# Mixer's short matmuls in the full 128x128 shape, and a rebuilt router chain, in a one-core hybrid attention and MoE layer

## The chip, the core and the metric

The kernel runs on one core of one Trainium2 chip. Five engines take part, each with its own instruction queue: TensorE (PE; its weight loads show as PEld), VectorE (DVE), ScalarE (ACT), GpSimd (POOL) and SyncE (SP), which only issues DMAs here. The metric is the device time of one execution in microseconds; the number compared is the median of three runs.

## The reference, cut to what matters

One layer on 256 frames and 16 meta tokens (272 keys), 1024 wide, in fp32: chunk-causal windowed attention (8 heads of 64, 2 KV heads) beside chunkwise retention (4 heads of 128), an output projection, and a top-4-of-32 MoE with a clamped SwiGLU.

```python
proj = rms_norm(h, norm_mix_g) @ w_in            # 1024 x 2816: q_a k_a v_a | q_r k_r v_r g_r
attn = headwise_rms(swa_sink_attention(q_a, k_a, v_a, ...))
ret  = group_norm(retention(q_r, k_r, v_r)) * silu(g_r)
h = h + concatenate([attn, ret]) @ w_out
xf = rms_norm(h, norm_ffn_g)
logits = xf @ router_w + router_b                # (tokens, 32)
top_vals, top_idx = top_k(logits, 4); gate_w = softmax(top_vals)
for e in range(32):
    gu = xf @ w_gate_up[e] + b_gate_up[e]        # 1024 x 2048
    gate, up = min(gu[:, :1024], 7), clip(gu[:, 1024:], -7, 7)
    y = ((up + 1) * gate * sigmoid(1.702 * gate)) @ w_down[e] + b_down[e]
    moe += combine[:, e] * y
h = h + moe
```

## The kernel before, in words

All weights stream through `ring`, 17 slots of 1 MB in SBUF. SP issues the loads in the order of use and waits for a slot to be used up (`chunk_used`, which PE raises behind the last matmul of each chunk) before it fills it again. An expert is 12 chunks: 8 of `w_gate_up`, 4 of `w_down`, so 384 chunks in all. The first 17 of them go into slots that the mixer leaves: eight where `w_in` chunks were, one (slot 11) where the first chunk of `w_out` was, four (slots 12 to 15) where the mixer's table and probabilities lay, then three of `w_out` and one free slot. After that a chunk is only loaded when an expert chunk has been used.

The mixer runs group by group, written out by hand: KV, QA, KR, QR, VR, GR are column groups of `w_in`. `project` puts tokens on the output's partitions; `project_turned` (KR, QR) puts features there. Small matmuls stand between the projection's, so that DVE and ACT can work on them meanwhile: scores beside QR (`first_scores`, `more_scores`), transposes of probabilities and the retention products beside VR (`beside_values`), values and `retain` beside GR (`beside_gates`). KV, KR and VR also need the 16 left-over (meta) tokens, which `project` does for KV and VR with four 32-column matmuls a step into bank 4 (L1046).

- `score` (L1083): one head, 64 rows of q and k, 144 or 256 keys; 16 such matmuls. DVE adds the ALiBi term to each (L746).
- `retain` (L1150 to L1152): per head and token tile one matmul over the 16 rows of the left-over tokens, then one or two over 128 rows.
- The output projection (L1244) covers token tile 0, then tile 1. DVE adds it to `h` (L829), ACT sums squares (L601), POOL takes the power, DVE normalises (L836), PE transposes (`transpose_h`, L1073), DVE takes the result times the norm's gain (L842), and `router_logits` (L1258) makes 128 x 32 logits with the tokens' features as weights.
- `choose` (L857 to L862) takes the four largest of 32 per token as a mask. Matmuls with a triangle (`tri`) and with ones give each token's rank at its expert (L1312 to L1317). `make_sel` (L891) turns ranks into a one-hot matrix and `gather` (L1325) multiplies it with the normalised tokens, which were split into three bf16 parts for this (`rest`, `low_part` on DVE, `high_part`, `middle_part` on ACT): 24 bf16 matmuls for half the features of two experts.
- Then the head (the first expert's eight gate/up chunks, L1363) and a loop over groups of four experts. In a step of the loop: a gather, `spread` (adding an expert's rows back, L1332), `add_bias` (L1356), 8 chunks of gate/up of the next expert, 4 of down (L1386) of this one.

A plain matmul of fp32 stands as two MATMUL records in the trace, a transpose and a bf16 matmul as one.

## Time and profile before

| | us |
|---|---|
| median of 3 runs (1109.54 to 1110.4) | 1109.95 |
| the profiled execution | 1109.74 |
| its span in the profile | 1107.9 |
| PE busy | 1022.7 (92%) |
| DVE busy | 284.0 (26%) |
| ACT busy | 107.8 (10%) |
| DMA moved | 425.44 MB, mean 384 GB/s |

The profile divides the span into 40 slices of 27.7 us. PE is an engine whose busy share is high nearly everywhere, since a pipelined matmul counts as busy to its modelled end. The DMA line shows the core's 16 DMA engines: they are full in the last 33 slices but the very last, and partly idle only in slices 3 to 7. The clock line shows what TensorE was granted, in tenths of full speed. A window is a stretch of the span for which the same quantities are summed.

### The profile page before, as it was taken

The numbers are of one execution on the slowest core, as the hardware profiler recorded it, in microseconds if no ns is written. First come the engines' busy times: TensorE is split into PE (matmuls) and PEld (weight loads), VectorE is DVE, ScalarE is ACT, GpSimd is POOL, SyncE is SP. The second block draws the span as 40 slices with busy tenths as digits, with TensorE's granted clock in tenths as the row PEclk, the third lists the DMA queues.
The fourth block names the chain that finished last, engine by engine and source line by source line (L and its number), as shares of the span: only waits on it lengthen the run. The fifth ranks groups of instructions, "written<-read, shape, count | busy, mean of one in ns | idle before, by whom it ended". The sixth has DMA issues, their size and how long they took to land.

```text
span 1107.9 us, 13511 instructions
## 1 busy us (share of the span) xinstructions
PE 1022.7 (92%) x5135; PEld 388.8 (35%) x5135; DVE 284.0 (26%) x620; ACT 107.8 (10%) x217; POOL 30.2 (3%) x28
## 2 busy tenths in 40 slices
PE   7999999999999999999999999999999999999987
PEld 4754445333333332332323333333322333233322
DVE  2241353332222222222122221222222221222213
ACT  2022211100000100000000000000000000000000
POOL 1510100000000000000000000000000000000000
PEclk9999998999999999999999999999999999999999
DMA  9952275999999999999999999999999999999996
GB/s 304 389 234 77 76 319 196 423 421 421 421 421 422 422 422 422 422 422 422 421 422 422 423 422 422 421 422 422 423 422 422 421 422 423 422 422 421 421 423 268
DMA packets 65031, 425.44 MB, mean 384 GB/s; under 512 B 6864, under 2 KB 7888, under 8 KB 15760
## 3 DMA queue, kind: packets, MB, share of 16 engines
q1 hardware_dynamic: 65008, 425.13, 93.4%
q8 instruction: 15, 0.25, 0.1%
q14 instruction: 8, 0.07, 0.0%
HBM read 424.06 MB, written 1.05 MB: 384 GB/s over the span
## 4 chain that ended last, share of the span: by engine, by line
PE 48%; DMA 32%; SPq 17%; issue 1%; DVE 1%; ACT 0%; POOLq 0%; DVEq 0%
DMA ring<-in_w_down 29%; PE bank L1363 19%; SPq L405 10%; PE bank L1386 7%; SPq L414 7%; PE bank L1041 5%; PE bank L1332 3%; PE bank L1065 3%; PE bank L1244 3%; PE bank L1325 2%; DMA ring<-in_w_gate_up 2%; PE bank L1356 1%; PE bank L1376 1%; PE bank L1083 1%; PE bank L1337 1%
## 5 line engine op out<-in xcount | busy, mean ns | idle before, releaser
L1363 PE MATMUL bank<-ring,area 128*64 128x512 f32 x2048 | 458.8, 596 | 13.0 <-DMA ring<-in_w_gate_up 13.0
L1386 PE MATMUL bank<-ring,area 128*64 128x512 f32 x1024 | 242.3, 601 | 51.3 <-DMA ring<-in_w_down 51.3
L1363 PEld LDWEIGHTS bank<-ring,area 128*64 128x64 f32 x2048 | 136.6, 136 | 294.3 <-issue 222.8
L952 DVE TENSOR_TENSOR h<-h,bank 128x512 f32<-128x512 f32 x128 | 81.9, 681 | 261.9 <-PE bank L1332 261.9
L1386 PEld LDWEIGHTS bank<-ring,area 128*64 128x64 f32 x1024 | 66.4, 136 | 223.7 <-issue 116.7
L938 DVE TENSOR_SCALAR area<-bank 128x512 f32<-128x512 f32 x32 | 22.1, 691 | 218.8 <-PE bank L1363 218.8
L906 DVE TENSOR_TENSOR area<-bank,table 128x512 f32<-128x512 f32 x32 | 22.1, 691 | 218.0 <-PE bank L1325 218.0
L1332 PE MATMUL bank<-area 64*128 64x512 f32 x256 | 72.0, 640 | 0.8 <-ACT area L634 0.8
L1041 PE MATMUL bank<-ring,xT 128*128 128x512 f32 (+1 forms) x128 | 56.1, 574 | 7.3 <-DMA ring<-in_w_in 6.7
L1325 PEld LDWEIGHTS bank<-area 128*128 128x128 bf16 x792 | 45.4, 99 | 27.5 <-issue 26.0
L1325 PE MATMUL bank<-area 128*128 128x128 bf16 x792 | 51.2, 222 | 1.4 <-DVE area L891 1.4
L630 ACT COPY area<-bank 128x512 f32<-128x512 f32 x32 | 18.8, 586 | 314.7 <-PE bank L1376 314.7
L626 ACT ACTIVATE area<-area 128x512 f32<-128x512 f32 x32 | 20.2, 630 | 262.8 <-DVE area L938 262.8
L634 ACT COPY area<-bank 128x512 f32<-128x512 f32 x32 | 18.8, 586 | 244.7 <-PE bank L1386 244.7
L1065 PE MATMUL bank<-xT,ring 128*128 128x272 f32 x128 | 33.5, 405 | 0.0
L1041 PEld LDWEIGHTS bank<-ring,xT 128*128 128x128 f32 x128 | 23.9, 202 | 27.2 <-issue 19.1
L1244 PE MATMUL bank<-ring,xT 128*128 128x512 f32 x64 | 28.4, 597 | 2.0 <-DVE xT L797 1.1
L1376 PEld LDWEIGHTS bank<-table,area 128*128 128x128 f32 x128 | 17.8, 209 | 26.0 <-issue 26.0
L1065 PEld LDWEIGHTS bank<-xT,ring 128*128 128x128 f32 x128 | 23.0, 189 | 7.2 <-issue 2.3
L1376 PE MATMUL bank<-table,area 128*128 128x128 f32 x128 | 23.9, 309 | 0.0
L942 DVE SCALAR_TENSOR_TENSOR area<-area 128x512 f32<-128x512 f32 x32 | 22.1, 692 | 3.3
L1332 PEld LDWEIGHTS bank<-area 64*128 64x128 f32 x256 | 19.4, 184 | 9.8 <-issue 2.9
(166 smaller groups left out, 387.2 us busy)
## 6 DMA issues: line engine op xcount, KB each, us to landing
ring<-in_w_gate_up SPq DMA_DIRECT2D x256, 1024.0 KB, 26.6
ring<-in_w_down SPq DMA_DIRECT2D x127, 1024.0 KB, 26.5
ring<-in_w_in SPq DMA_DIRECT2D x10, 1024.0 KB, 15.8
ring<-in_w_out SPq DMA_DIRECT2D x4, 1024.0 KB, 15.4
ring<-in_mixer_table SPq DMA_DIRECT2D x1, 1136.0 KB, 19.0
xT<-in_xT SPq DMA_DIRECT2D x2, 544.0 KB, 4.9
ring<-in_w_in SPq DMA_DIRECT2D x2, 512.0 KB, 5.9
h<-in_x SPq DMA_DIRECT2D x1, 1024.0 KB, 9.5
```

The lines of the kernel that those rows point to most:

```text
L405: sp.dma_start(slot(s), gu[bass.ds(e, 1), k].rearrange("e p n -> (e p) n")).then_inc(slot_full[s], 16)
L414: sp.dma_start(slot(s), dn[bass.ds(e, 1), c].rearrange("e p n -> (e p) n")).then_inc(slot_full[s], 16)
L906: V.tensor_tensor(dst, four(bank[4][:]), spread_cols(g_ffn[:, h0:h0 + 4], 4, 2 * CAP), ALU.mult).then_inc(xg_sb, 1)
L952: V.tensor_tensor(o, o, bank[b + j][:], ALU.add).then_inc(add_sb, 1)
L1041: ins = T.matmul(bank[(1, 7)[t] if g == VR else 2 * (g % 2) + t][:, 0:w], lhs, rhs, start=(k == 0), stop=(k == KT - 1))
L1065: ins = T.matmul(bank[banks[j]][:, 0:KEYS], src[:, kk * 512 + j * P:kk * 512 + (j + 1) * P], xT[:, k, :], start=(k == 0), stop=(k == KT - 1))
L1244: return T.matmul(bank[OUT_BANKS[2 * t + j]][:], xT[:, k, t * P:(t + 1) * P], out_chunk(k)[:, (k % 2) * D + j * 512:(k % 2) * D + (j + 1) ...
L1325: ins = T.matmul(bank[4][:, k * P:(k + 1) * P], xs[i][:, t, (h0 + k) * P:(h0 + k + 1) * P], sel[:, t, :], start=(i == 0 and t == 0), stop= ...
L1332: ins = T.matmul(bank[b + j][:], selT[r0:r0 + CAP, t, :], y[r0:r0 + CAP, :], start=True, stop=True)
L1363: ins = T.matmul(bank[f][CAP * j:CAP * (j + 1), :], lhs, src[:, c0:c0 + 512], start=False, stop=(k == KT - 1))
L1376: ins = T.transpose(bank[3][:, b * P:(b + 1) * P], act_o[:, 256 * jj + i:256 * jj + 256:2], ident)
L1386: ins = T.matmul(o[CAP * j:CAP * (j + 1), :], lhs, src[:, i * D + j * 512:i * D + (j + 1) * 512], start=(c == 0 and i == 0), stop=(c == 3 ...
```

## The change

In the mixer, `score` takes two heads at once: 128 rows of q (two heads) against `kz`, in which each KV head's keys stand twice, once over zeros in the lower and once in the upper 64 rows, so that the output has both heads' scores side by side (8 matmuls of 288 or 512 columns). The left-over values' columns (VR) leave `project` and run together after VR's two chunks. The left-over part of retention becomes one matmul per token tile for all four heads, against a block-diagonal `vrm` (512 columns); retention goes tile by tile instead of head by head.

In the router, `h` is transposed raw; the norm's gain is multiplied into the router's weights beforehand, and the row's 1/rms into the logits afterwards. The logits are made turned (32 experts on partitions, four feature groups beside each other), copied by DVE, and summed and turned by a matmul with `expert`. ACT normalises. Ranks of tile 0 are made before tile 1's logits. The tokens are not split: `gather` is 8 fp32 matmuls (16 records). For the first expert it goes feature block by feature block (`gather_one`, 128 columns each), between the head's chunks.

In the diff `take` and `normalise` are ACT's, `take_logits` and `take_one` DVE's, and what follows from `score` on is PE's; the last piece is the head.

```diff
-        kaT = m.take(P, KV_HEADS, KEYS)
+        kz = m.take(P, 2 * KV_HEADS, KEYS)
-        xs = [m.take(P, NT, D, dt=BF16) for _ in range(3)]
-        sel = m.take(P, NT, 2 * CAP, dt=BF16)
+        lt = m.take(P, NT, P)
+        sel = m.take(P, NT, 2 * CAP)
...
 def take(g):
-    last = S.activation(vrm, bank[4][:, 0:RD], ACT.Copy, scale=ssx2[:, 2:3])
+    act.wait_ge(vrm_zero, 1)
+    for j in range(RH):
+        js = slice(32 * j, 32 * j + 32)
+        last = S.activation(vrm[js, j, :], bank[4][js, 0:RD], ACT.Copy, scale=ssx2[js, 2:3])
...
+def normalise(t):
+    act.wait_ge(rstd_ready, POWERS - 1 + t)
+    S.activation(xr[:, t, :], h[:, t, :], ACT.Copy, scale=sso[:, t:t + 1]).then_inc(xf_ready, 1)
...
+V.tensor_tensor(wr, wr, spread_cols(g_ffn, KT, E), ALU.mult).then_inc(wr_ready, 1)
...
+def take_logits(t):
+    dve.wait_ge(logit_ps, 2 * t + 1)
+    V.tensor_copy(lt[:, t, :], bank[LOGIT_BANKS[t]][:, 0:P]).then_inc(lt_sb, 1)
+def take_one(k, b, n):
+    dve.wait_ge(head_ps, n)
+    V.tensor_scalar(xg_part(0, k), bank[b][:, 0:P], g_ffn[:, k:k + 1], None, ALU.mult).then_inc(head_sb, 1)
...
-def score(t, hd):
-    r0 = HD * (hd % 2)
-    T.matmul(bank[5 + (i + 1) % 3][:, 0:c1 - c0], qaT[r0:r0 + HD, hd // 2, t * P:(t + 1) * P],
-             kaT[r0:r0 + HD, hd // 4, c0:c1], start=True, stop=True).then_inc(score_ps, 1)
+def score(t, b):
+    T.matmul(bank[5 + i % 3][:, 0:2 * (c1 - c0)], qaT[:, b, t * P:(t + 1) * P],
+             kz[:, 2 * g:2 * g + 2, c0:c1], start=True, stop=True).then_inc(score_ps, 1)
...
+def retain_left(t):
+    T.matmul(bank[t][:], tok_q(attm, t), vrm, start=True, stop=False)
...
 project(VR, beside_values)
 project(VR, beside_values)
+project_left_values()
...
 def transpose_h(t):
-    pe.wait_ge(xf_ready, t + 1)
+    pe.wait_ge(h_ready, t + 1)
 def router_logits(t):
+        r0 = 32 * (k % 4)
-        ins = T.matmul(bank[(0, 7)[t]][:, 0:E], xT[:, k, t * P:(t + 1) * P], wr[:, k, :], start=(k == 0), stop=(k == KT - 1))
+        ins = T.matmul(b[r0:r0 + E, 0:P], wr[:, k, :], xT[:, k, t * P:(t + 1) * P], start=(k < 4), stop=(k >= 4))
...
 def gather(h0):
     for k in range(4):
-        for i in range(3):
-            for t in range(NT):
-                ins = T.matmul(bank[4][:, k * P:(k + 1) * P], xs[i][:, t, (h0 + k) * P:(h0 + k + 1) * P], sel[:, t, :],
+        for t in range(NT):
+            ins = T.matmul(bank[4][:, k * P:(k + 1) * P], xr[:, t, (h0 + k) * P:(h0 + k + 1) * P], sel[:, t, :],
...
 for k in range(KT):
-    if k == 1:
-        gather(4)
-    if k == 4:
-        pe.wait_ge(xg_sb, r * E + 2)
+    pe.wait_ge(head_sb, r * KT + (k + 1))
     pe.wait_ge(slot_full[ring_slot(k)], head_full(k, r))
     gate_up(k, slot(ring_slot(k)), xg_of(0, 0, k))
+    if k == 0:
+        pe.wait_ge(head_sb, r * KT + 2)
+    if k < KT - 2:
+        gather_one(k + 2, (4, 7)[k % 2])
+    if k == 4:
+        pe.wait_ge(gatew_ready, 2)
+        transpose_gsel()
```

At the end of the loop a next round's first two gathers (`gather_one` twice, with DVE's `take_one` between them) stand where one `gather` stood, and its `add_bias` now follows the last down chunk.

PE beside QR, at scores 6 to 8 of 16. L1065 is the projection of QR, L1083 a score of one head. Before:

```order
L1083 MATMUL bank<-area 128x144 [waits score_sb]
L1065 MATMUL bank<-xT,ring 128x272 x2
L1083 MATMUL bank<-area 128x144 [waits score_sb]
L1065 MATMUL bank<-xT,ring 128x272
L1065 MATMUL bank<-xT,ring 128x272 [waits slot_full6]
L1083 MATMUL bank<-area 128x144 [waits score_sb]
L1065 MATMUL bank<-xT,ring 128x272 x2
L1083 MATMUL bank<-area 128x144 [waits score_sb]
L1083 MATMUL bank<-area 128x256 [waits score_sb]
```

Now (L1106 is the projection, L1124 a score of two heads):

```order
L1124 MATMUL bank<-area 128x288
L1106 MATMUL bank<-xT,ring 128x272 x3
L1106 MATMUL bank<-xT,ring 128x272 [waits slot_full6]
L1124 MATMUL bank<-area 128x288 [waits score_sb]
L1106 MATMUL bank<-xT,ring 128x272 x4
L1124 MATMUL bank<-area 128x512 [waits score_sb]
L1106 MATMUL bank<-xT,ring 128x272 x4
L1124 MATMUL bank<-area 128x512 [waits score_sb]
```

There is a score after every fourth matmul of the projection instead of after every second, and it has twice the columns.

PE from the end of the output projection to tile 1's logits. L1244 is the output projection, L1073 `transpose_h`, L1258 the logits. Before:

```order
L1244 MATMUL bank<-ring,xT 128x512 [waits slot_full1] x2
L1073 MATMUL bank<-table,xr 128x128 [waits xf_ready]
L1073 MATMUL bank<-table,xr 128x128 x7
L1244 MATMUL bank<-ring,xT 128x512 [waits slot_full2] x2
L1258 MATMUL bank<-table,xT 128x32 [waits xfT_sb]
L1258 MATMUL bank<-table,xT 128x32 x3
L1258 MATMUL bank<-table,xT 128x32 [waits xfT_sb]
L1258 MATMUL bank<-table,xT 128x32 x3
L1073 MATMUL bank<-table,xr 128x128 [waits xf_ready]
L1073 MATMUL bank<-table,xr 128x128 x7
L1258 MATMUL bank<-table,xT 128x32 [waits xfT_sb]
```

Now (L1286, L1114, L1303; L1309 sums the logits, L1371 to L1373 are rank and totals of tile 0):

```order
L1114 MATMUL bank<-table,h 128x128 [waits h_ready]
L1114 MATMUL bank<-table,h 128x128 x7
L1286 MATMUL bank<-ring,xT 128x512 [waits slot_full1] x2
L1303 MATMUL bank<-xT,table 32x128 [waits xfT_sb,router_scaled]
L1303 MATMUL bank<-xT,table 32x128 x3
L1303 MATMUL bank<-xT,table 32x128 [waits xfT_sb]
L1303 MATMUL bank<-xT,table 32x128 x3
L1286 MATMUL bank<-ring,xT 128x512 [waits slot_full2] x2
L1309 MATMUL bank<-table,area 128x32 [waits lt_sb]
L1371 MATMUL bank<-mask,table 128x32 [waits mask_ready,ones_set]
L1372 MATMUL bank<-mask,ones 128x32
L1373 MATMUL bank<-mask,ones 128x32
```

The transposes of `h` moved ahead of two matmuls of the projection, the logits of tile 0 ahead of its last two, and tile 0's ranks ahead of tile 1's transposes.

DVE around the last addition to `h` (the one that waits for `chunk_used`). L836 normalises, L842 takes the transposes, L829 adds. Before:

```order
L836 TENSOR_SCALAR xr<-h,small 128x1024 [waits rstd_ready]
L829 TENSOR_TENSOR h<-h,bank 128x512 [waits out_ps]
L842 TENSOR_TENSOR xT<-bank,table 128x4x128 [waits xfT_ps,dve_chain]
L842 TENSOR_TENSOR xT<-bank,table 128x4x128 [waits xfT_ps]
L829 TENSOR_TENSOR h<-h,bank 128x512 [waits chunk_used]
L848 TENSOR_TENSOR xr<-xr,area 128x1024 [waits high_part]
L677 TENSOR_SCALAR small<-small 128x1 [waits squares_summed]
L836 TENSOR_SCALAR xr<-h,small 128x1024 [waits rstd_ready]
```

Now (L842 adds, L858 copies the turned logits, L863 to L869 is the choice for tile 0, L875 its rank, L880 its half of `sel`):

```order
L842 TENSOR_TENSOR h<-h,bank 128x512 [waits out_ps]
L858 COPY area<-bank 128x128 [waits logit_ps,dve_chain]
L863 SCALAR_TENSOR_TENSOR lx<-bank,small,table 128x32 [waits logit_ps,rstd_ready]
L865 MAX small<-lx 128x8 [waits dve_chain]
L866 COPY small<-small 128x4 [waits dve_chain]
L867 MATCH_REPLACE lrep<-small,lx 128x40 [waits dve_chain]
L868 TENSOR_SCALAR mask<-lrep 128x32 [waits dve_chain]
L869 TENSOR_SCALAR small<-small 128x1
L842 TENSOR_TENSOR h<-h,bank 128x512 [waits chunk_used]
L875 SCALAR_TENSOR_TENSOR rank<-bank,mask 128x32 [waits rank_ps,mask_ready]
L880 TENSOR_SCALAR area<-table,rank 128x64 [waits dve_chain]
```

Tile 0's whole choice now stands ahead of the addition that completes tile 1 of `h`.

## Rows read from the trace of the kernel before

**Rows 1.** The page: the span, and what DMA moved in 40 equal slices.

```profile
span 1107.9 us, 13511 instructions
...
GB/s 304 389 234 77 76 319 196 423 421 421 421 421 422 422 422 422 422 422 422 421 422 422 423 422 422 421 422 422 423 422 422 421 422 423 422 422 421 421 423 268
```

**Rows 2.** Windows: stretch, us, busy by engine (x instructions), PEclk, DMA share, GB/s.

```profile
168.00:180.80 12.80, 10.57 (x74) 8.07 (x74) 7.21 (x33) 4.52 (x6) 0.00 (x0) 0.66 0.01 2
...
186.00:1080.00 894.00, 829.82 (x4260) 283.79 (x4258) 209.42 (x429) 67.06 (x124) 0.00 (x0) 1.00 1.01 422
```

**Rows 3.** Windows of the same kind: the QR stage and the VR stage.

```profile
50.17:76.52 26.35, 25.69 (x99) 15.27 (x97) 9.72 (x23) 5.28 (x24) 9.03 (x7) 1.00 0.73 283
76.52:99.72 23.20, 23.20 (x137) 10.68 (x137) 6.23 (x17) 6.15 (x21) 0.00 (x0) 1.00 0.23 89
```

**Rows 4.** Timeline of PE, KR then QR stage: start, us, engine, line, xcount.

```profile
34.52 14.93 PE L1065 MATMUL bank<-xT,ring 128*128 128x272 f32 x64
...
61.87 0.51 PE L1083 MATMUL bank<-area 64*128 64x144 f32 x2
62.31 1.19 PE L1065 MATMUL bank<-xT,ring 128*128 128x272 f32 x4
63.43 0.70 PE L1083 MATMUL bank<-area 64*128 64x144 f32 x4
...
65.17 0.70 PE L1083 MATMUL bank<-area 64*128 64x256 f32 x2
```

**Rows 5.** Timeline of PE and ACT, leftover columns of KV, then VR end.

```profile
14.46 0.32 PE L1046 MATMUL bank<-ring,xT 128*32 128x64 f32 x8
14.71 1.13 PE L1041 MATMUL bank<-ring,xT 128*128 128x256 f32 x4
...
97.45 1.98 PE L1041 MATMUL bank<-ring,xT 128*128 128x512 f32 x4
...
99.36 0.43 PE L1046 MATMUL bank<-ring,xT 128*32 128x128 f32 x8
...
101.07 0.37 ACT L545 ACTIVATE area<-bank,small 128x128 f32<-128x128 f32 x1
```

**Rows 6.** Timeline of PE, retention of one head.

```profile
105.56 0.48 PE L1150 MATMUL bank<-area,ring 16*128 16x128 f32 x2
105.97 0.49 PE L1151 MATMUL bank<-area 128*128 128x128 f32 x2
...
107.13 0.39 PE L1152 MATMUL bank<-area 128*128 128x128 f32 x2
```

**Rows 7.** Timeline of PE, router, head of the rounds, first experts.

```profile
160.83 1.87 PE L1258 MATMUL bank<-table,xT 128*128 128x32 f32 x16
...
166.36 3.62 PE L1258 MATMUL bank<-table,xT 128*128 128x32 f32 x16 [0.64 <-DVE xT L842]
...
173.69 2.74 PE L1325 MATMUL bank<-area 128*128 128x128 bf16 x24 [1.36 <-DVE area L891]
...
177.92 1.94 PE L1363 MATMUL bank<-ring,area 128*64 128x512 f32 x8
...
181.24 12.24 PE L1363 MATMUL bank<-ring,area 128*64 128x512 f32 x56
...
196.94 7.04 PE L1363 MATMUL bank<-ring,area 128*64 128x512 f32 x32
...
222.87 7.04 PE L1363 MATMUL bank<-ring,area 128*64 128x512 f32 x32
```

**Rows 8.** Windows: TensorE between router and head, its granted clock.

```profile
168.00:177.00 9.00, 7.07 (x44) 6.39 (x43) 6.52 (x32) 3.01 (x5) 0.00 (x0) 0.52 0.00 0
```

**Rows 9.** Timeline of DVE, second addition to h, one token tile's choice.

```profile
161.03 0.69 DVE L829 TENSOR_TENSOR h<-h,bank 128x512 f32<-128x512 f32 x1 [0.80 <-PE bank L1244]
...
170.01 0.19 DVE L857 TENSOR_TENSOR lx<-bank,table 128x32 f32<-128x32 f32 x1 [0.88 <-PE bank L1258]
...
171.03 0.18 DVE L862 TENSOR_SCALAR mask<-lrep 128x32 f32<-128x32 f32 x1
```

More of the change, by code:

```diff
@@ L230, in build @@
         m.take(P, RH * (KEYS + P) - NT * 512)
-        vrm = m.take(P, RD)
         vr = m.take(P, NT, 512)
@@ new lines, in take_rank, with sel_tile @@
+            def take_rank(t):
+                dve.wait_ge(mask_ready, t + 1)
+                dve.wait_ge(rank_ps, t + 1)
+                link(V.scalar_tensor_tensor(rank[:, t, 0:E], bank[RANK_BANKS[t]][:, 0:E], 1.0, mask[:, t, :], ALU.add, ALU.mult))
+            def sel_tile(e, t):
+                for c in range(2):
+                    ins = V.tensor_scalar(sel[:, t, c * CAP:(c + 1) * CAP], iota1[:, 0:CAP], rank[:, t, bass.ds(e + c, 1)],
+                                          None, ALU.is_equal)
+                return ins
@@ L977, in _ @@
             with dve.Fori(0, rounds) as r:
[L978 to L981 removed]
+                for k in range(2, KT):
+                    take_one(k, (4, 7)[k % 2], r * KT + (k + 1))
                 make_sel(2)
@@ L1303, in _, with add_bias @@
                     ins.then_inc(chunk_used, 1)
-                    transpose_h(0)
+                    router_logits(0)
             ins.then_inc(chunk_used, 1)
-            router_logits(0)
+            sum_logits(0)
+            def add_bias(n):
+                pe.wait_ge(pick_ready, n + 1)
+                pe.wait_ge(gu_read, n + 1)
+                for f in range(2):
+                    for j in range(2):
+                        c0 = f * FF + j * 512
+                        T.matmul(bank[f][CAP * j:CAP * (j + 1), :], pick, bias[:, c0:c0 + 512], start=True, stop=False)
@@ L1327, in gather, with gather_one @@
                 ins.then_inc(xg_ps, 1)
+            def gather_one(k, b):
+                for t in range(NT):
+                    ins = T.matmul(bank[b][:, 0:P], xr[:, t, k * P:(k + 1) * P], sel[:, t, :], start=(t == 0), stop=(t == NT - 1))
+                ins.then_inc(head_ps, 1)
             def spread(t, b=6):
```

337 lines of the change are left out of this document (174 added, 163 removed).

## The prediction

> **What bounds the kernel now.** I began with the page's two lines on DMA over time: 421 to 423 GB/s from slice 8 on, and gaps in slices 3 to 7 [rows 1]. The windows sharpen this. From 186 to 1080 us DMA moves 422 GB/s without a pause, from 168 to 180.8 it moves nothing [rows 2]. A chunk of 1 MB (1,048,576 bytes) takes 2.48 us at that rate, an expert of 12 chunks 29.8. PE needs 25.9 us for an expert while it has chunks at hand: its first gate/up stretches of two neighbours start at 196.94 and 222.87 [rows 7]. So from 186 us on the time is DMA's, and a shorter time needs an earlier start of DMA's unbroken stream. It starts when PE gives back the first ring slot of the head, at 177.92 + 1.94 = 179.9 [rows 7]; DMA moves data about 1 us later. Two things set that moment: PE's time through the mixer, during which DMA only fills slots that the mixer gives up, and the router's chain of handshakes.
>
> DMA doesn't follow the first release alone. After it, the second chunk is released at 181.24 + 1.94 = 183.2, the eighth at 193.5, and the ninth only at about 198.8 (196.94 and one chunk more), since DVE's activation, `spread` and the bias lie between [rows 7]. Let a load start 1 us after its slot is free and last 2.48. The first ends at 183.3, the second starts at 184.2, and the eight from the second to the ninth run unbroken to 204.1. The ninth's own release would allow 198.8 + 1 + 2.48 = 202.3. So releases have 1.8 us to spare at the ninth chunk, and behind it DMA has a backlog. If PE is earlier by X at that point, DMA's stream gains at most 1.8 + X there, however early the first release.
>
> **Mixer: QR and scores.** The stage takes 26.35 us, PE idle 0.66 of it, at its end [rows 3]. KR, the same projection without anything between, takes 14.93 us for 64 records, that is 1.72 ns a column of a full fp32 matmul [rows 4]. A score of 144 columns takes 0.44 us from its start to the next operation and one of 256 takes 0.63, against 0.25 and 0.44 by that rate; the two projection matmuls behind one take 1.12 instead of 0.93 [rows 4]. So each turn to 64 rows and back costs about 0.19 us twice. Afterwards there are 4 x 288 + 4 x 512 = 3200 columns, as many as before, 5.5 us, and no turn. 14.9 + 5.5 = 20.4, and the wait at the end, where VR's first matmul needs DVE's last addition, doubles with two heads behind one score, to about 1.2. That is 21.6: 4.7 us saved. Bounds: 3.0 if only the turn into a score goes away, 5.3 if the end wait stays as it is.
>
> The Trainium skill, "TensorEngine Tiling (Array Packing)", section "Tiling Modes", says that changing the tiling mode drains the engine. The 0.19 us on either side of a score agree. The same page, "Overview", promises up to 2x for a contraction of 64 rows, which speaks against the full shape. The trace has one pair side by side, 64 and 64 rows, at 63.43: both scores (144 and 256 columns) take 0.70 us, as one of 256 alone does [rows 4]. If all 16 scores ran so, the full shape would give back 2.7 of the 4.7 us; 14 of them have a projection matmul beside them instead, so the sum loses 0.25 by this rule.
>
> **Mixer: VR and its left-over columns.** 23.20 us [rows 3]. Eight groups of 32-column matmuls go, 0.36 us each (99.36 to the next at 99.72), and the projection ahead of one takes 1.91 (97.45 to 99.36) where 1024 columns make 1.76 [rows 5]: 8 x 0.51 = 4.1. They return in one row: 0.25 us a group is what KV's take with 64 columns, 0.36 what VR's take now, so 2.0 to 2.9; I take 2.2, near the lower, since the turns are gone. Then a new wait. ACT's last copy of VR ends at 101.4 [rows 5], just ahead of PE's first use at 101.6. It now has four slices of `vrm` instead of one piece, at 0.3 us apiece by that row 0.9 more, and PE is made to wait about 0.6; behind the waiting PE stand GR's chunks, and nobody else. Net 1.3, between 0.3 and 2.0.
>
> **Mixer: retention.** A head takes 1.79 us (105.56 to 107.35) [rows 6], four 7.2. Each 16-row matmul and each 128-row one next to it costs 0.41, an undisturbed one 0.22 [rows 6]. Afterwards two of 512 columns (0.88 each) and twelve at 0.22, 4.4. Saved 2.8, between 2.0 and 3.2.
>
> Together the mixer gives 8.8 us, between 6 and 10.3. The output projection behind it keeps its order. Edits that I put at nothing: zeroing `kz` and `vrm` (POOL is idle), keys in four pieces on DVE and the router's weights times the gain (about 1.5 us of DVE, whose next deadline, QR's transposes, is several us off), two tiles' statistics in another order. Their cover gone, they cost at most that 1.5.
>
> **Router, on the clock of before.** Tile 0's choice moves ahead of the addition that completes `h`, which now waits for `sum_logits(0)`, and that for the projection's last matmuls. Addition at 161.03 before [rows 9]; now the sum is there at 162.0, the choice takes 1.2 (170.01 to 171.21) [rows 9], the addition ends at 164.0. Behind it wait PE's transposes and ACT's squares of tile 1. Transposes and two copies: 166.1. Logits: eight matmuls in four column groups, 0.8 us with the full clock, 1.5 with half; copy and sum 0.8 to 1.0, choice 1.2, rank 0.8 to 1.0, `sel` 0.4 (estimates from the same kinds of step in the old chain, where a small operation of DVE takes 0.2 with a handshake and a small matmul 0.3 or 0.6): ready at 170.1 to 171.2, where before it was 173.6 (PE's gather at 173.69) [rows 7]. Then two `gather_one` (0.9 or 1.8 together, against 2.74 for the gather of before), the read of the number of rounds and a first chunk: the first release comes at 173.5 with the full clock and at 176.0 with half.
>
> Which clock? The same logits take 1.87 us at 160.83 and 3.62 at 166.36 [rows 7], and the granted clock between 168 and 177 is 0.52, the lower level of 1.2 GHz [rows 8]. PE had been idle before it fell and had run a 2.74 us gather before it rose. Afterwards PE has the same gaps and less work between them, so I take half, and 176.0: 3.9 us earlier.
>
> **Head.** Before, the seven chunks after the first took 193.5 - 179.9 = 13.6 us with one gather of 1.4. Now 7 x 1.72 = 12.0, six `gather_one` at 0.44 plus a turn each way (0.3 together), 4.5, and two transposes 0.6: 17.1. So 3.5 of the 3.9 us go, and X is 0.4; the fp32 gather ahead of expert 1 (16 records at 0.13 against 1.45 for the 24) takes 0.3 more of it. X = 0.1. By the rule above the stream gains 1.8 + 0.1 = 1.9 us. With the full clock X is 2.6 and the gain 4.4. Bounds: 0 (DVE's handshakes cost the head another 2 us) and 5.
>
> **Loop and end.** The fp32 gather adds about 0.6 us to PE's 25.9 per expert; DMA's 29.8 cover it. Uncovered it would be 32 x 0.6. At the end, `add_bias` (0.6) lies under ACT's copy of y, and two `gather_one` with a round trip to DVE take what the one gather took. 0 to 0.4 us.
>
> **Sum.** 8.8 + 1.9 = 10.7, less 0.1: span 1107.9 - 10.6 = 1097.3, execution 1109.74 - 10.6 = 1099.1; the median of the runs is 0.2 above the profiled one, so 1099.3.
>
> **Rivals.**
> - Head not the limit: the clock stays up through the router, or `gather_one` costs nearly its columns only. The stream gains 4.4, the time is 1096.8. For it: the new chain has less waiting. Against: the 0.52 of before. 20%.
> - The turns cost little of themselves and DVE or ACT take PE's place in the mixer: the lower bounds 3.0, 0.3 and 2.0, then 1.9: 7.2 less, 1102.8. For it: scores are handed over in pairs, `vrm` in four pieces. Against: DVE is busy 9.7 of 26.35 us in QR, 6.2 of 23.2 in VR [rows 3]. 16%.
> - The change does nothing for the stream since the ring isn't full when PE is ready, and DMA's fills decide. DMA would have to be late by 9 us; it idles 12.8 us there [rows 2]. 2%, 1108.
> - Slower: the fp32 gather makes PE the bound of the loop. It decides from 29.8 - 25.9 = 3.9 us more per expert, a gather of 5.4 us. At 6 us PE needs 30.4, and 32 x 0.6 = 19 less 10.6 gives 1118. For it: 32 passes of 128 columns instead of 24, and weights of fp32. Against: 0.22 us for a full fp32 matmul of 128 columns [rows 6] makes 1.8. 3%.
>
> **How the numbers follow.** The forecast has 59%, the first rival 20, the second 16, no effect 2, slower 3. The range reaches from inside the first rival's far side to behind the second's time: 1095.5 to 1103.5. What a measurement of this kernel can tell from no change is about 0.2%, 2.2 us: all cases but the last two are faster by more. Faster 0.95, same 0.02, slower 0.03.
>
> **What would show it.** QR's stage at 21.6 us and VR with its columns at 21.9; PE waiting some 0.6 us for ACT's `vrm`; retention 4.4 us in all; the second addition to `h` ending at 164.0 - 8.8 = 155.2; a granted clock near 0.5 until the head; first release near 167.2; eight head chunks with gathers between in some 19 us; DMA at 422 GB/s from about 172 us on with one gap of a microsecond or two before the ninth chunk; PE at 26.5 us per expert. Wrong it would be if DMA's stream began much earlier than 10 us ahead of before's, or if PE waited for DVE between the head's chunks.

## The result, and the profile after

| | before | after |
|---|---|---|
| median of the runs | 1110.18 us (1109.54 to 1110.58, 4 runs) | 1097.57 us (1096.91 to 1098.37, 4 runs) |
| profiled execution, its span | 1109.74, 1107.9 us | 1097.74, 1096.0 us |
| PE busy | 1022.7 us | 1025.8 us |

The ratio is 0.9885, with a 95% interval from 0.9873 to 0.9897: 12.8 us faster (11.4 to 14.1). Forecast were 1099.3, with a range of 1095.5 to 1103.5.

The page of the kernel after, with the lines that answer to [rows 1] and three rows of its fifth part (busy us, mean ns | idle before, and what ended it):

```profile
span 1096.0 us, 13036 instructions
...
GB/s 300 388 248 112 95 292 327 416 420 421 421 422 422 421 421 422 422 422 421 422 422 421 422 421 422 422 422 422 422 422 422 421 422 422 422 422 421 422 420 278
...
L1420 PE MATMUL bank<-ring,area 128*64 128x512 f32 x2048 | 459.6, 597 | 2.7 <-DMA ring<-in_w_gate_up 0.9
L1443 PE MATMUL bank<-ring,area 128*64 128x512 f32 x1024 | 240.9, 600 | 47.2 <-DMA ring<-in_w_down 47.2
...
L1388 PE MATMUL bank<-area,xr 128*128 128x128 f32 x480 | 61.5, 281 | 0.0
```

The reader is to see two things. PE is busy 3 us longer than before and the kernel is 12 us faster. And PE still waits 47.2 us for DMA ahead of the down chunks (L1443; 51.3 before): the loop is still DMA's. The fp32 gather (L1388, 61.5 us for 480 records) lies in PE's spare time. What moved is when the bytes of the stream start to flow: slice 7 of the GB/s line shows it (327, where [rows 1] has 196).

The mixer in the windows of the kernel after, QR with its scores and VR with its left-over columns, against 26.35 and 23.20 in [rows 3] (stretch, us, busy by engine, PEclk, DMA share, GB/s):

```profile
50.04:71.30 21.26, 20.20 (x83) 15.04 (x81) 9.18 (x23) 5.28 (x24) 10.57 (x9) 1.00 0.94 358
71.30:92.35 21.05, 21.05 (x136) 11.69 (x136) 6.23 (x17) 6.15 (x21) 0.00 (x0) 1.00 0.11 45
```

PE's timeline through the same stages (start, us, line, shape, count, what ended the idle time ahead):

```profile
52.33 0.65 PE L1124 MATMUL bank<-area 128*128 128x288 f32 x2
52.82 2.00 PE L1106 MATMUL bank<-xT,ring 128*128 128x272 f32 x8
...
61.60 1.02 PE L1124 MATMUL bank<-area 128*128 128x512 f32 x2
...
71.30 1.96 PE L1069 MATMUL bank<-ring,xT 128*128 128x512 f32 x4 [1.05 <-DVE ring L759]
...
90.47 1.96 PE L1079 MATMUL bank<-ring,xT 128*32 128x128 f32 x64
92.35 1.98 PE L1069 MATMUL bank<-ring,xT 128*128 128x512 f32 x4
95.22 1.07 PE L1157 MATMUL bank<-ring,vam 16*64 16x512 f32 x4 [0.88 <-ACT area L558]
...
99.05 1.02 PE L1187 MATMUL bank<-area,ring 128*128 128x512 f32 x2
99.91 0.39 PE L1192 MATMUL bank<-area 128*128 128x128 f32 x2
```

Two scores of 144 columns each are now one of 288, which takes 0.49 us (52.33 to 52.82), and one of 512 takes 0.86 (1.02 for the two records, the modelled end of the last included): the rate of a full fp32 matmul, 1.7 ns a column, with no turn on either side. A turn is the extra time when PE goes from one tile shape to another. The two waits that the change brought are there as well, 1.05 us for DVE at 71.30 and 0.88 for ACT's four slices of `vrm` at 95.22.

PE's timeline from the last step of the router to the first expert, against [rows 7]:

```profile
161.08 2.05 PE L1395 MATMUL bank<-area,xr 128*128 128x128 f32 x8 [0.48 <-DVE area L880]
163.06 3.41 PE L1420 MATMUL bank<-ring,area 128*64 128x512 f32 x8
166.39 0.71 PE L1395 MATMUL bank<-area,xr 128*128 128x128 f32 x4
167.03 1.94 PE L1420 MATMUL bank<-ring,area 128*64 128x512 f32 x8
...
179.80 3.65 PE L1420 MATMUL bank<-ring,area 128*64 128x512 f32 x16
183.38 2.05 PE L1388 MATMUL bank<-area,xr 128*128 128x128 f32 x16
...
186.88 5.32 PE L1420 MATMUL bank<-ring,area 128*64 128x512 f32 x24
```

And DMA in windows from the first release on, which answers to the end of [rows 2]:

```profile
156.00:162.00 6.00, 4.73 (x30) 2.92 (x31) 3.12 (x17) 2.96 (x4) 0.56 (x1) 0.50 0.49 208
...
168.00:172.00 4.00, 4.00 (x22) 1.61 (x18) 0.35 (x1) 0.00 (x0) 0.00 (x0) 1.00 0.93 383
172.00:176.00 4.00, 4.00 (x22) 1.49 (x20) 0.70 (x2) 0.00 (x0) 0.00 (x0) 1.00 1.02 408
176.00:180.00 4.00, 4.00 (x24) 1.90 (x22) 0.44 (x2) 1.66 (x2) 0.00 (x0) 1.00 1.00 381
...
188.00:192.00 4.00, 4.00 (x20) 1.25 (x18) 0.65 (x2) 0.00 (x0) 0.00 (x0) 1.00 0.87 324
...
196.00:200.00 4.00, 4.00 (x21) 1.43 (x22) 0.98 (x2) 0.37 (x1) 0.00 (x0) 1.00 1.01 422
```

The first chunk runs slowed (3.41 us where the next takes 1.94), after a granted clock of 0.50 between 156 and 162. Then chunk and gather alternate every 2.51 us. DMA is hardly idle from 168 to 180 us by its share (0.93 to 1.02), and still moves 381 to 408 GB/s, not 422; around the ninth release (188.6) it falls to 324, and only from 196 it is at 422. In the kernel before it was at 422 from 192 on:

```profile
192.00:196.00 4.00, 3.98 (x36) 1.93 (x32) 2.34 (x4) 0.63 (x1) 0.00 (x0) 1.00 1.00 422
```

So the unbroken stream does not begin earlier than before. The lead is made ahead of it, by bytes that flow while the releases still come one by one. DMA's issues of after, once for the first release alone (166 to 168.5 us) and then for 165 to 182 us, show what such a load takes (count, KB, median us from issue to landing):

```profile
ring<-in_w_down SPq DMA_DIRECT2D x1, 1024.0 KB, 4.7
```

```profile
ring<-in_w_gate_up SPq DMA_DIRECT2D x4, 1024.0 KB, 7.2
ring<-in_w_down SPq DMA_DIRECT2D x3, 1024.0 KB, 6.1
```

With an issue about every 2.5 us and 6 to 7 us to landing, two or three loads are under way at a time.

To measure a lead of the stream, I use the bytes moved by a moment well inside the steady part, 260 us, divided by 0.422 MB per us. The rows are DMA's summaries of that stretch, of after:

```profile
DMA packets 16580, 76.83 MB, mean 295 GB/s; under 512 B 1472, under 2 KB 2496, under 8 KB 9600
```

Before it was 72.06 MB. The difference is 4.77 MB, 11.3 us of stream (by 196 us it is 4.77 MB as well). The span is 11.9 us shorter.

### The profile page after: what moved, and what is told of

Same layout as the page of the kernel before. It is cut to its first block, busy times and chain, and to the rows that moved or that the text cites. A ratio compares the mean times of both kernels' runs of the same rounds, so it can differ in the third digit from the quotient of the medians.

```text
span 1096.0 us, 13036 instructions
## 1 busy us (share of the span) xinstructions
PE 1025.8 (94%) x4845; PEld 404.1 (37%) x4845; DVE 281.5 (26%) x629; ACT 108.3 (10%) x219; POOL 31.9 (3%) x31
## 3 DMA queue, kind: packets, MB, share of 16 engines
HBM read 424.06 MB, written 1.05 MB: 388 GB/s over the span
## 4 chain that ended last, share of the span: by engine, by line
PE 37%; SPq 36%; DMA 23%; issue 3%; DVE 1%; ACT 0%; DVEq 0%; ACTq 0%
SPq L407 23%; DMA ring<-in_w_down 22%; SPq L416 12%; PE bank L1420 12%; PE bank L1443 7%; PE bank L1069 5%; PE bank L1106 3%; PE bank L1286 3%; PE bank L1401 2%; PE bank L1388 1%; PE bank L1395 1%; SPq L444 1%; PE bank L1433 1%; PE bank L1124 0%; DMA ring<-in_w_in 0%
## 5 line engine op out<-in xcount | busy, mean ns | idle before, releaser
L1443 PE MATMUL bank<-ring,area 128*64 128x512 f32 x1024 | 240.9, 600 | 47.2 <-DMA ring<-in_w_down 47.2
L1420 PEld LDWEIGHTS bank<-ring,area 128*64 128x64 f32 x2048 | 140.1, 137 | 276.9 <-issue 234.6
L1443 PEld LDWEIGHTS bank<-ring,area 128*64 128x64 f32 x1024 | 67.0, 136 | 217.3 <-issue 118.9
L1388 PEld LDWEIGHTS bank<-area,xr 128*128 128x128 f32 x480 | 55.8, 191 | 24.3 <-issue 24.3
L1388 PE MATMUL bank<-area,xr 128*128 128x128 f32 x480 | 61.5, 281 | 0.0
L1106 PE MATMUL bank<-xT,ring 128*128 128x272 f32 x128 | 30.9, 393 | 0.0
L1286 PE MATMUL bank<-ring,xT 128*128 128x512 f32 x64 | 28.7, 598 | 2.0 <-DVE xT L814 1.1
L1106 PEld LDWEIGHTS bank<-xT,ring 128*128 128x128 f32 x128 | 24.2, 190 | 6.2 <-issue 1.4
## 6 DMA issues: line engine op xcount, KB each, us to landing
ring<-in_w_gate_up SPq DMA_DIRECT2D x256, 1024.0 KB, 26.5
```

The costliest lines, as they stand in the source:

```text
L1106: ins = T.matmul(bank[banks[j]][:, 0:KEYS], src[:, kk * 512 + j * P:kk * 512 + (j + 1) * P], xT[:, k, :], start=(k == 0), stop=(k == KT - 1))
L1286: return T.matmul(bank[OUT_BANKS[2 * t + j]][:], xT[:, k, t * P:(t + 1) * P], out_chunk(k)[:, (k % 2) * D + j * 512:(k % 2) * D + (j + 1) ...
L1388: ins = T.matmul(bank[4][:, k * P:(k + 1) * P], xr[:, t, (h0 + k) * P:(h0 + k + 1) * P], sel[:, t, :], start=(t == 0), stop=(t == NT - 1))
L1420: ins = T.matmul(bank[f][CAP * j:CAP * (j + 1), :], lhs, src[:, c0:c0 + 512], start=False, stop=(k == KT - 1))
L1443: ins = T.matmul(o[CAP * j:CAP * (j + 1), :], lhs, src[:, i * D + j * 512:i * D + (j + 1) * 512], start=(c == 0 and i == 0), stop=(c == 3 ...
```

## The experiments

Times are medians. Each kernel was timed beside the kernel before, whose median was 1110.17, 1111.12 and 1109.73 us in the three groups of runs, each on another chip (e1 to e4, e5 to e8, e9 to e11). So the ratio to before is what is compared, and "of before" below is the ratio times 1110.2.

**e1_mixer: the mixer's part alone** (`kz`, two heads to a score, the left-over columns in one row, `vrm` in a block form, retention with 512 columns). The router and the head are the kernel before's. Its core on PE:

```diff
-                T.matmul(bank[5 + (i + 1) % 3][:, 0:c1 - c0], qaT[r0:r0 + HD, hd // 2, t * P:(t + 1) * P],
-                         kaT[r0:r0 + HD, hd // 4, c0:c1], start=True, stop=True).then_inc(score_ps, 1)
+                T.matmul(bank[5 + i % 3][:, 0:2 * (c1 - c0)], qaT[:, b, t * P:(t + 1) * P],
+                         kz[:, 2 * g:2 * g + 2, c0:c1], start=True, stop=True).then_inc(score_ps, 1)
```

> The mixer's part of the change alone, with the router, the bf16 gather and the head of before. My theory: everything behind the mixer moves by what TensorE gains in it (9.6 us by the two traces, from the last transposes of the mixer at 128.01 to 118.44), and DMA's unbroken stream with it: 1110.2 - 9.6 = 1100.6 us, and from the first release of the head to the end the trace is as before. Rival A (DMA's fills decide once TensorE is faster): less than 7 us gained, 1103 or more, and TensorE waits for DMA in the head. Rival B (the router's part gives nothing, the mixer all): 1097.6.

1100.4 us, ratio 0.9911 (0.9896 to 0.9926), that is 9.9 us less, as the theory had it; both rivals lie outside the interval.

**e2_router: the router's part alone** (raw transposes, turned logits, fp32 gather, head by feature block), on the mixer of before. Its core in the head:

```diff
+                    pe.wait_ge(head_sb, r * KT + (k + 1))
                     pe.wait_ge(slot_full[ring_slot(k)], head_full(k, r))
                     gate_up(k, slot(ring_slot(k)), xg_of(0, 0, k))
+                    if k < KT - 2:
+                        gather_one(k + 2, (4, 7)[k % 2])
```

> The router's part of the change alone (raw transposes, turned logits, fp32 gather, head by feature block), with the mixer of before. My theory: the first release comes 3.9 us earlier, but the head takes 3.5 us longer, so the ninth chunk's release is 0.1 to 0.5 us earlier, and the stream gains 1.8 us more than that: 2.3 us, 1107.9. Rival A (DMA's stream follows the first release): 3.9 us, 1106.3. Rival B (head and fp32 gather eat all of it): no change, 1110.

1108.13 us, ratio 0.9982 (0.9973 to 0.9991), 2.0 us less, which leaves out both rivals. The two parts add up to 11.9 of the 12.8 measured together, within the intervals. By 260 us e1 had moved 76.08 MB and e2 72.93: stream leads of 9.5 and 2.1 us. So the split of the prediction, 8.8 and 1.9, holds: the mixer is four fifths of the gain.

**e7_pairs64: only the order of the scores.** Is a score dear because it isn't full in shape, or because PE turns for it? The kernel before, arithmetic untouched:

```diff
-                if i >= 3:
-                    pe.wait_ge(score_sb, i - 2)
+                if i >= 2 and hd % 2 == 0:
+                    pe.wait_ge(score_sb, i - 1)
...
-                if i >= 2:
-                    score(0, i - 2)
+                if i % 2 == 0 and i >= 2:
+                    n = i // 2 - 1
+                    score(n // 4, 2 * (n % 4))
+                    score(n // 4, 2 * (n % 4) + 1)
```

> The kernel before, only the order of its 16 scores changed: heads 2b and 2b+1 (64 rows each, other rows of the array, other banks) stand side by side, behind every fourth projection matmul of QR, where single scores stood behind every second. The arithmetic is the same. Theory: a score's price is its visit to the 64-row shape and two of them overlap, as the one pair at 63.43 does: QR takes 14.9 + 4 x 0.62 + 4 x 0.81 + a wait of 1.1 at its end = 21.8 us instead of 26.35, 1105.7 us. Rival 1, the visits are halved but the scores run one behind the other: QR 24.5 us, 1108.3. Rival 2, DVE's two additions per pair hold PE up: QR over 25, 1109 and more.

1105.7 us, ratio 0.9958 (0.9945 to 0.9972), 4.7 us less; both rivals lie outside the interval. PE's timeline in it:

```profile
60.08 0.52 PE L1083 MATMUL bank<-area 64*128 64x144 f32 x4
60.52 2.10 PE L1065 MATMUL bank<-xT,ring 128*128 128x272 f32 x8
62.55 0.70 PE L1083 MATMUL bank<-area 64*128 64x256 f32 x4
63.19 2.10 PE L1065 MATMUL bank<-xT,ring 128*128 128x272 f32 x8
...
71.84 1.96 PE L1041 MATMUL bank<-ring,xT 128*128 128x512 f32 x4 [1.05 <-DVE ring L746]
```

Two scores of 144 columns and 64 rows take 0.44 us together (60.08 to 60.52), two of 256 take 0.64 (62.55 to 63.19): as long as a single one did before [rows 4]. QR takes 50.17 to 71.84, 21.67 us, where the change's full shape takes 21.26. So nine tenths of what the full shape gives QR can be had by setting neighbours beside each other. Two things save here, and e7 doesn't part them: two heads on different rows of the array run at the same time (1600 of 3200 columns at 1.7 ns, 2.7 us, an estimate), and there are 8 visits to the 64-row shape instead of 15, at two turns of 0.19 (another 2.7); the end wait takes 0.4 back. That a turn has a price is seen beside them: the same four projection matmuls take 2.03 us behind a pair of 64 rows (60.52 to 62.55) and 1.83 behind a score of the full shape (52.82 to 54.65 in after). The Trainium skill, "TensorEngine Tiling (Array Packing)", section "Overview", puts a contraction of 64 rows, with two tiles of the array at work, at up to twice the speed; the pair's 0.64 us against 0.63 for one agrees.

**e4_warm: the clock of the router.** The kernel after, with 14 matmuls of 128 columns on constants set into PE's waits between the logits and the head (6, 1, 1, 3 and 3), their results read by nobody:

```diff
+            def warm(n, b):
+
+                for _ in range(n):
+                    T.matmul(bank[b][:, 0:P], tri, ident, start=True, stop=True)
...
             sum_logits(0)
+            warm(6, 6)
```

> The changed kernel with 14 matmuls of 128 columns whose result nobody reads, put into TensorE's waits of the router (6 behind the sum of tile 0's logits, 1 behind the transposes of tile 1, 1 behind its logits, 3 behind the first expert's bias, 3 behind the ranks). My theory: TensorE's clock stays at its upper level, the router and the first chunk run at full speed, all releases come some 2.5 us earlier, the time falls by 2.5 us to 1095.1. Rival A (the clock falls all the same): the fillers cost 0 to 1.5 us, 1097.6 to 1099. Rival B (the clock stays up but the time is set elsewhere): no change.

1096.72 us, ratio 0.9878 (0.9863 to 0.9893). The mechanism is there in full:

```profile
156.00:162.00 6.00, 5.28 (x48) 3.80 (x40) 3.87 (x21) 3.20 (x5) 0.56 (x1) 1.00 0.44 186
```

```profile
162.11 1.94 PE L1430 MATMUL bank<-ring,area 128*64 128x512 f32 x8 [0.76 <-DVE area L894]
163.98 0.71 PE L1404 MATMUL bank<-area,xr 128*128 128x128 f32 x4
```

(the first row a window as above, then PE's timeline; L1430 is a chunk of the head, L1404 `gather_one`). The granted clock is 1.00 instead of 0.50, the first chunk takes 1.94 us instead of 3.41, the first release comes 2.4 us earlier. (In e11 below, the program of after once more, the first chunk took 2.54 us: how much the low clock costs differs by execution.) The Trainium skill, "TensorE: Matmul & The Clock Gate", in its Part 1 on the clock gate, says that "the default state is throttled, and activity releases the throttle"; the granted clock of 1.00 with the filler agrees. The gain in time is only 0.8, and I ran both kernels again, **e10_warm_again** and **e11_after_again**:

> e4_warm once more, beside the others of this call: 1096.7 us, 0.9 us below the kernel after in the same call if the difference is real, and 0 to 0.5 below if it was the draw of the runs.

> The kernel after once more, beside the two: 1097.6 us. Where its clock stays at 0.998 over the run instead of 0.995, 1097.1.

1097.66 (1095.62 to 1099.07; ratio 0.9886, 0.9870 to 0.9903) and 1097.39 us (ratio 0.9893, 0.9876 to 0.9909). The intervals overlap: as a gain in time e4's edit isn't shown. Its stream leads that of the kernel after by 1.7 us ((77.56 - 76.83) / 0.422) and e11 by 1.4. The profiled run of e10 tells why the draw is so wide. Windows of e10, then of e4, same program:

```profile
80.00:100.00 20.00, 19.12 (x118) 9.66 (x117) 2.20 (x8) 5.03 (x14) 0.00 (x0) 0.93 0.27 106
```

```profile
80.00:100.00 20.00, 19.12 (x123) 9.90 (x122) 2.19 (x8) 5.07 (x14) 0.00 (x0) 1.00 0.28 106
```

In e10 the clock fell in the VR stage, where PE is busy 19.12 of 20 us in both, and everything behind it is 1.7 us later. A dip of this kind, which comes in some executions of a program and not in others, is as large as the effect that I tried to measure.

**e5_delay_after and e6_delay_before: what the ninth release is worth.** Nine matmuls of 128 columns behind the eighth chunk of the head, in the kernel after and in the kernel before:

```diff
+                for _ in range(9):
+                    T.matmul(bank[4][:, 0:P], tri, ident, start=True, stop=True)
                 with pe.Fori(0, GROUPS - 1) as g:
```

> The kernel after, with nine more matmuls of 128 columns (2.0 us at 0.22 us each) on PE between the eighth chunk of the head and expert 1's gather. They release no slot and delay none of the first eight; only the ninth chunk's release comes 2.0 us later. Theory of the ninth release (after, its spare time of 1.8 us is already spent, since the trace of the kernel after shows chunk 9 started when its data had been there): all of it counts, 1099.6 us. Rival, a backlog of loads in the queue still hides it: within 0.5 us of the kernel after, 1098.

> The kernel before, with the same nine matmuls (2.0 us) at the same place, behind the eighth chunk of the head. Theory of the prediction: in the kernel before the ninth release has 1.8 us to spare, so 0.2 us of the 2.0 are left: 1110.4 us. Rival, every microsecond that PE is late in the head is a microsecond of the stream: 1112.2. If the spare time is smaller than thought, in between.

e5 1101.1 us, ratio 0.9905 (0.9890 to 0.9920), 2.2 us above the kernel after by its ratio; e6 1110.53, ratio 1.0000 (0.9991 to 1.0009), nothing. The interval of e6 leaves out its rival of 1112.2. That of e5 overlaps with that of the kernel after, so by time alone its cost is only likely; the stream below shows it. The same work at the same place counts in full in one kernel and hardly at all in the other. PE's timeline of e6 at the place (the added matmuls are L1470), then DMA's bytes by 260 us in it:

```profile
193.33 2.27 PE L1470 MATMUL bank<-table 128*128 128x128 f32 x18
...
198.39 7.03 PE L1363 MATMUL bank<-ring,area 128*64 128x512 f32 x32
```

```profile
DMA packets 15915, 71.95 MB, mean 277 GB/s; under 512 B 1402, under 2 KB 2426, under 8 KB 9530
```

Chunk 9 starts at 198.39 instead of 196.94, 1.45 us later, since 0.5 us of a wait for DVE went under the filler, and the stream loses 0.11 MB, 0.3 us. So the kernel before had about 1.2 us to spare there. In e5 the ninth release comes 2.5 us later than in after (0.4 of it an already later head in that execution) and the stream 2.6 us.

**e3_whole: the head's blocks in two whole gathers again.** The kernel after, with `gather_one` replaced in the head by one gather of four blocks ahead of the first chunk and one behind it:

```diff
-            gather_one(0, 4)
-            gather_one(1, 7)
+            gather_four(0)
...
-                        pe.wait_ge(head_sb, r * KT + 2)
-                    if k < KT - 2:
-                        gather_one(k + 2, (4, 7)[k % 2])
+                        gather_four(4)
```

> The changed kernel with the first expert's tokens gathered in two whole gathers of four feature blocks each, as before the change (but in fp32): one ahead of the head, one behind its first chunk. My theory, that the ninth release decides: the first release comes about 1.1 us later than in the changed kernel, the eighth 1.2 us earlier, since four changes between the shapes are saved; the time falls by 1.2 us, to 1096.4. Rival (the first release decides): it rises by 1.1, to 1098.7.

1098.64 us, ratio 0.9901 (0.9885 to 0.9916): my expectation of 1096.4 missed, though the ninth release did come 1.9 us earlier than in after (chunk 9 from 184.94). The number is that of my rival, but not by its mechanism: the first release was to come 1.1 us later and came 0.4 later, and the stream leads the kernel after by 0.7 us ((77.13 - 76.83) / 0.422). PE's timeline of e3:

```profile
164.90 1.94 PE L1430 MATMUL bank<-ring,area 128*64 128x512 f32 x8 [0.87 <-DVE area L899]
166.77 2.05 PE L1405 MATMUL bank<-area,xr 128*128 128x128 f32 x16
168.75 7.09 PE L1430 MATMUL bank<-ring,area 128*64 128x512 f32 x32
...
184.94 3.60 PE L1430 MATMUL bank<-ring,area 128*64 128x512 f32 x16
```

The second gather stands between the first chunk and the second, whose release therefore comes at 168.75 + 1.75 = 170.5, 1.7 us later than in after (167.03 + 1.75 = 168.8).

Why the time isn't lower by the 0.7 of the stream stays open. The spans of the two traces are 1096.3 and 1096.0. At expert 30's second down chunk e3 is still 0.65 us ahead (1070.32 against 1070.97); at its third it is level (1073.51, behind a wait of 0.58 for DMA, against 1073.52), and the whole gather that follows costs it another 0.2.

**e9_warm_whole: e3 and e4 together.**

> e3_whole and e4_warm together: matmuls that keep the clock up in the router's waits, and the head's blocks gathered in two whole fp32 gathers, the first ahead of the first chunk, the second behind it. From e3_whole's trace, 2.0 us earlier for the clock: first release 0.8 us later than e4_warm's 163.98, second release 2.1 us later (the second gather), then no turns, so that the eighth and the ninth come 1.5 us earlier. Theory, the ninth release alone decides: 1.5 us less than e4_warm, 1095.2 us. Rival, the early releases count as well, since the queue runs with one load at a time until the ninth: between 0 and 1.0 us less, 1096.3. In a pair with e3_whole, both theories want the clock's whole 2.0 us: 2.0 less than its 1098.6.

1095.61 us (1095.41 to 1095.74), ratio 0.9871 (0.9855 to 0.9888), the fastest kernel of the study. PE's timeline and DMA's bytes:

```profile
163.18 1.94 PE L1440 MATMUL bank<-ring,area 128*64 128x512 f32 x8 [0.86 <-DVE area L899]
...
167.03 7.09 PE L1440 MATMUL bank<-ring,area 128*64 128x512 f32 x32
...
183.21 3.17 PE L1440 MATMUL bank<-ring,area 128*64 128x512 f32 x14
```

```profile
DMA packets 16745, 78.04 MB, mean 300 GB/s; under 512 B 1489, under 2 KB 2513, under 8 KB 9617
```

It differs from e3 by the filler matmuls, and so the clock, alone: chunk 2 starts 1.7 us earlier, chunk 9 too, and the stream leads by (78.04 - 77.13) / 0.422 = 2.2 us more; the ratio is 0.0030 lower, 3.3 us, where 2.0 were expected. All four runs of e9 lie below all four of e3, though in other groups, and the two intervals overlap by 0.0003. So that the router's low clock costs time is likely by the times, and shown by the stream. Against e4_warm the ninth release comes 1.3 us earlier and the stream 1.1 us (78.04 against 77.56 MB), while the times say 0.8 us beside e4 and 1.7 beside e10. The theory's 1.5 and its rival's 1.0 at most can't be told apart by these.

**A rule for the stream, from thirteen traces.** Let S be 260 us less the megabytes moved by then over 0.422. With t2 and t9 the ends of the second and of the ninth chunk's matmuls:

| kernel | head | t2 | t9 | S | S - t2 | S - t9 |
|---|---|---|---|---|---|---|
| before | whole | 183.0 | 198.7 | 89.2 | -93.8 | -109.4 |
| e6_delay_before | whole | 182.9 | 200.1 | 89.5 | -93.4 | -110.6 |
| e7_pairs64 | whole | 178.3 | 194.0 | 84.6 | -93.7 | -109.4 |
| e1_mixer | whole | 173.3 | 189.0 | 79.7 | -93.6 | -109.3 |
| e3_whole | whole | 170.5 | 186.7 | 77.2 | -93.3 | -109.4 |
| e9_warm_whole | whole | 168.8 | 184.9 | 75.1 | -93.7 | -109.9 |
| e2_router | by block | 177.7 | 197.5 | 87.2 | -90.5 | -110.3 |
| after | by block | 168.8 | 188.6 | 77.9 | -90.9 | -110.7 |
| e5_delay_after | by block | 169.2 | 191.1 | 80.5 | -88.7 | -110.6 |
| e4_warm | by block | 166.4 | 186.2 | 76.2 | -90.2 | -110.0 |

e8, e10 and e11, by block as well, have -110.0, -110.1 and -110.3 in the last column. Where the gather stands whole behind the first chunk, the second release sets the stream (S - t2 constant within 0.5 us) and the ninth has 0.4 to 1.0 us to spare against the -110.3 of the others, all of it used up in e6; with the head by block the ninth sets it (S - t9 constant within 0.7). The rule is a fit to these traces and no run was predicted by it beforehand. In most of them the two ends move together, so the weight lies on the few where they don't: e5 and e6, with the filler between, and e3 and e9 against the other whole heads. By it, of the 1.9 us that e3's ninth release gained, the second release let only 0.7 through to the stream; it does not explain e3's time. It fits e5 and e6.

**e8_tail: the two gathers of a next round, moved to the end of the round** (from ahead of expert 30's last chunk, on e4_warm).

```diff
-                    if end == 2 and c == 3:
-                        pe.wait_ge(sel_ready, r * (E // 2) + (E // 2 + 1))
-                        gather_one(0, 4)
-                        pe.wait_ge(head_sb, r * KT + (KT + 1))
-                        gather_one(1, 4)
...
                 add_bias(r * E + E)
+                pe.wait_ge(sel_ready, r * (E // 2) + (E // 2 + 1))
+                gather_one(0, 5)
+                gather_one(1, 5, P)
```

> The kernel e4_warm, with the two small gathers of a next round moved from ahead of expert 30's last chunk to the end of the round, behind the last addition of the biases and without DVE's answer between them. In e4_warm's trace they stand at 1073.98 to 1075.78, 1.8 us, behind PE's last wait for DMA, and the stream is over by 1083 while PE works on to 1088. Theory: PE alone sets the tail, 1.8 us go and 1.3 come back at the end, where 0.43 of them stand in a wait for ACT: 0.9 us less than e4_warm's 1096.7, 1095.8 us. Rival: the stream takes the place of the gathers, the last chunks are waited for, and nothing is gained: 1096.7.

1097.3 us, ratio 0.9880 (0.9865 to 0.9895): nothing gained, the rival's result. The interval reaches down to the theory's 1095.8 too, so the traces have to decide. PE's timeline at the old place, in e4_warm and then in e8:

```profile
1073.98 0.71 PE L1404 MATMUL bank<-area,xr 128*128 128x128 f32 x4
...
1075.78 3.96 PE L1453 MATMUL bank<-ring,area 128*64 128x512 f32 x16
```

```profile
1075.24 1.94 PE L1454 MATMUL bank<-ring,area 128*64 128x512 f32 x8 [0.62 <-DMA ring<-in_w_down]
1077.61 1.94 PE L1454 MATMUL bank<-ring,area 128*64 128x512 f32 x8 [0.43 <-DMA ring<-in_w_down]
```

Where the gathers stood, PE now waits for DMA, 0.62 and 0.43 us. In e4's trace PE didn't wait for DMA there, because the gathers covered it. What follows these chunks starts at 1079.67 in e4 and at 1079.48 in e8: of the 1.8 us that were moved away, 0.2 are left. I had read "no wait behind this point" as "PE sets the end"; it only said that the two were level.

## Why the prediction came out as it did

The median was 1.7 us below the forecast, inside the range; the span lost 11.9 us where 10.6 were forecast. The mechanism held in its main lines: bytes that flow earlier, from two parts, and a loop whose own work doesn't matter. Its opening, that a shorter time needs an earlier start of the unbroken stream, doesn't hold as worded: 422 GB/s came from 196 us on, from 192 before, and the lead of 4.77 MB was there by then. Several steps missed, and partly cancelled:

- **QR and scores: 4.7 forecast, 5.09 measured** (26.35 to 21.26). The end wait is 1.05, not 1.2, and a score pair costs its columns. The reason given, the turns, fits after's 1.83 against e7's 2.03 us for the same matmuls. e7 shows beside it that the full shape isn't needed for the gain, though not how much of its own 4.7 is turns.
- **VR, left-over columns and the new wait: 1.3 forecast, 1.27 measured.** The stage with its columns takes 21.05 us. The prediction's 21.9 for it has the new wait inside, which falls behind it; without, it was 21.3. The 32 matmuls of the 32-column shape (64 records) in a row need 1.88 us, not 2.2, and the wait costs 0.88, not 0.6. Two small misses of opposite sign.
- **Retention: 2.8 forecast, 2.8 measured.** Its matmuls take 7.17 us before (four heads of 1.79) and 4.40 after (two of 0.86 and twelve of 0.22, as at 99.05 and 99.91). From the end of VR to the last transposes ahead of the output projection it is 26.09 us where it was 28.29, that is 2.20, or 3.1 without the 0.88 of the wait. The other 0.3 fits the work just ahead of each head's first 16-row matmul: the transpose there took 0.20 us before (118.36 to 118.56) and takes 0.11 now (109.78 to 109.89), a turn that the prediction left out. Retention wasn't tried alone.
- **The mixer together: 8.8 forecast, 9.57** (the last transposes at 118.44 instead of 128.01), 9.9 as time in e1. This is the term of the sum that was sized too small: by 0.4 in QR, by those 0.3, and by 0.13 ahead of QR (which starts at 50.04 instead of 50.17).
- **Second addition to `h`: forecast to end 164.0 on the clock of before.** It ended at 154.3, that is 163.9 with the mixer's 9.57.
- **Clock: half until the head**, and so it was (0.50 from 156 to 162), into the first chunk; **first release 176.0 on the clock of before**: 166.47 + 9.57 = 176.0.
- **Head: 17.1 forecast from the first release on, 17.0 measured** (166.4 to 183.4). With the first chunk the forecast was some 19 and the trace has 20.3 (163.06 to 183.38), since that chunk ran at the low clock.
- **Ninth release: X = 0.1 forecast, 0.5 measured** (188.6 + 9.57 = 198.2 against 198.7). The fp32 gather took nothing from it: in the trace of before PE waits 0.51 us for DVE ahead of the bias there, and in the kernel after the longer gather stands in that wait.
- **The spare time of the ninth release: 1.8 forecast, 0.9 to 1.2 measured** (e6, and S - t9 before). This step was wrong in size. It let every load take 2.48 us and start 1 us after its release, 3.5 us in all. In after the load of the first release lands 4.7 us behind its issue and the next ones 6.1 to 7.3, at 381 to 408 GB/s instead of 422. That this is the reason was not tried by itself. Nor was DMA at 422 GB/s from 172 us on, as forecast, but only from 196, with 324 around the ninth release. The forecast named a stream that starts much earlier than 10 us ahead as a sign of being wrong; the first release came 13.4 us earlier (166.47 against 179.86, where its own sum has 12.7), the full rate 4 us later (in windows of 4 us). Its error and that of X nearly cancel: 1.9 forecast, 1.7 measured as stream lead (11.3 less 9.57), 2.0 in e2. The 1.9 alone doesn't show the step right.
- **The loop: PE at 26.5 us per expert**, 26.45 in the trace, under DMA's 29.8.
- **The end: 0 to 0.4 lost.** Not so: the span gained 11.9 us and the stream 11.3, so some 0.6 us came back at the end. In e4's trace the gathers' 1.8 us there cover waits for DMA of 1.05, and e8 shows that their place costs nothing. The difference lies behind expert 30's second down chunk: from its start to the end of the span are 25.88 us in before (from 1082.02) and 25.03 in after (from 1070.97). Behind it PE waits for DMA twice in before, 0.50 and 0.45 us, and not in after. That this is the cause wasn't tried.

The rival with the clock up was priced at 1096.8. e4 built it: 1096.7 and 1097.7. That its number came out is in part luck: it had the stream gain 4.4 behind the mixer where the trace of e4 gives 13.0 - 9.7 = 3.3, and the mixer gave more than forecast. The first and the ninth release both moved by 2.4 us, near the 2.5 it had, but the spare time was smaller.

## What to carry to other kernels

A small matmul in another tile shape cost two turns of about 0.19 us here beside its columns; before its shape is changed, see whether two neighbours on different rows of the array can stand side by side, which gave 4.7 of 5.1 us here without touching the arithmetic. Where a ring feeds a DMA-bound loop, list the ends of the first chunks one by one and ask which of them the stream can't make up: the same filler of 2 us cost the stream 2.6 us in one head and 0.3 in the other. And a stretch without waits only says that two engines are level, so that taking work away there may only uncover the other.
